# Cached keys of the sample stored with features on partitions: a two-layer decoder trunk on eight cores

**Profile.** One profiled execution on the slowest core, in us unless ns is written; L12 is line 12 of the kernel. 1 busy time (PEld: TensorE's weight loads), 2 busy tenths in 40 slices (PEclk: granted clock), 3 DMA queues, 4 the chain that ended last, 5 costly groups with the idle time before them and its releaser, 6 DMA issues.

```text
span 1919.7 us, 30986 instructions; the slowest of 8 cores (1911.9 to 1919.7 us)
## 1 busy us (share of the span) xinstructions
PE 1822.0 (95%) x11538; PEld 909.2 (47%) x11728; DVE 865.7 (45%) x1512; ACT 662.7 (35%) x1186; POOL 127.9 (7%) x187
## 2 busy tenths in 40 slices
PE   5899989998999999999999999999899999999996
PEld 3445445554444555444444444555444444444444
DVE  3454445555342242242387776555543314223246
ACT  2565747666311101101122213566632110110154
POOL 3000001010110000000100001000111000000000
PEclk8899989999999999999999999999999999999999
DMA  9853345445946552251350004344584524131013
GB/s 186 165 135 103 61 97 92 75 67 72 139 68 97 83 83 34 53 84 16 59 74 1 2 1 72 66 67 67 78 125 71 80 34 66 22 46 33 1 46 132
DMA packets 114336, 136.92 MB, mean 71 GB/s; under 512 B 8262, under 2 KB 78126, under 8 KB 114159
## 3 DMA queue, kind: packets, MB, share of 16 engines
q0 software_dynamic: 90640, 99.76, 35.0%
q1 hardware_dynamic: 21599, 32.96, 5.8%
q10 hardware_dynamic: 1952, 2.21, 0.4%
HBM read 212.67 MB, written 14.58 MB: 118 GB/s over the span
## 4 chain that ended last, share of the span: by engine, by line
PE 82%; DMA 5%; DVE 4%; issue 3%; ACT 3%; SPq 2%; POOL 0%; DVEq 0%; ACTq 0%; POOLq 0%
PE pb L704 76%; SPq L488 2%; DMA slots<-w_in_even 2%; PE pb L1156 2%; DMA W<-cv 1%; PE pb L951 1%; DVE hA L1938 1%; DMA W<-ck 1%; ACT hA L1456 1%; PE pb L1048 1%; DMA W<-W 1%; DMA KT<-x_p 1%; PE pb L1142 0%; PE pb L1176 0%; DVE hA L2337 0%
## 5 line engine op out<-in xcount | busy, mean ns | idle before, releaser
L704 PE MATMUL pb<-hA,slots 128*128 128x512 bf16 x4342 | 972.9, 381 | 21.8 <-DVE hA L1938 8.4
L704 PEld LDWEIGHTS pb<-hA,slots 128*128 128x128 bf16 x4456 | 433.0, 98 | 534.1 <-issue 33.4
L2232 DVE TENSOR_TENSOR W<-W,pb 128x512 bf16<-128x512 f32 x168 | 115.5, 688 | 477.3 <-PE pb L704 448.4
L1732 ACT ACTIVATE W<-pb 128x512 f32<-128x512 f32 x168 | 100.3, 597 | 661.6 <-PE pb L704 661.5
L704 PE MATMUL pb<-W,slots 128*128 128x512 bf16 (+1 forms) x1426 | 306.0, 373 | 7.5 <-DVE hA L2337 5.8
L2254 DVE TENSOR_TENSOR xT<-xT,pb 128x512 f32<-128x512 f32 (+1 forms) x264 | 174.4, 671 | 109.3 <-PE pb L704 109.0
L704 PEld LDWEIGHTS pb<-W,slots 128*128 128x128 bf16 x1456 | 141.4, 98 | 165.6 <-issue 8.5
L1938 DVE SCALAR_TENSOR_TENSOR hA<-xT,prm,W 128x512 bf16<-128x512 f32 x192 | 131.6, 746 | 54.3 <-ACT W L1479 54.3
L704 PE MATMUL pb<-slots 128*128 128x512 bf16 x497 | 111.0, 379 | 2.7 <-DVE xT L1956 1.9
L1956 DVE TENSOR_TENSOR xT<-xT,pb 128x512 f32<-128x512 f32 x128 | 83.5, 685 | 59.3 <-PE pb L704 59.3
L1456 ACT ACTIVATE hA<-xT 128x4096 bf16<-128x4096 f32 (+1 forms) x27 | 83.7, 3109 | 16.9 <-DVE xT L2254 11.0
(11 more groups left out here) (286 smaller groups left out, 1441.7 us busy)
## 6 DMA issues: line engine op xcount, KB each, us to landing
W<-ck POOLq DMA_DIRECT2D x32, 512.0 KB, 5.3
W<-cv POOLq DMA_DIRECT2D x32, 512.0 KB, 7.8
slots<-w_gate POOLq DMA_DIRECT2D x12, 768.0 KB, 10.2
slots<-w_up POOLq DMA_DIRECT2D x12, 768.0 KB, 14.5
slots<-w_down POOLq DMA_DIRECT2D x6, 1536.0 KB, 22.8
W<-W SPq DMA_DIRECT2D x96, 67.5 KB, 2.6
slots<-w_in_odd POOLq DMA_DIRECT2D x10, 512.0 KB, 10.2
slots<-wq_x POOLq DMA_DIRECT2D x8, 512.0 KB, 10.5
```

The costliest lines, as they stand in the source:

```text
L704: inst = p.e.matmul(out, lhsT=l, rhs=r, start=start and i == 0, stop=stop and i == n - 1)
L1732: p.e.activation(out=silu_buf(p), in_=bk(("g", l, f, t))[:, :], func=AF.Silu).then_inc(*T.tick("a_silu", (l, f, t), frees=("g", l, f, t)))
L2232: p.e.tensor_tensor(out=act[:, f - g_first(g), t, :], in0=silu_buf(p), in1=bk(("u", l, f, t))[:, :], op=ALU.mult).then_inc(*T.tick("v_act" ...
```

**Starting point.**

| what | value |
|---|---|
| time of the profiled execution | 1925.97 us |
| its span, slowest core | 1919.7 us |
| timed runs | 1925.97, 2093.61, 2220.91 us |
| spans of the cores | 1911.9 to 1919.7 us |
| granted TensorE clock, mean of each core | 0.981 to 0.984 |
| PE, DVE, ACT, POOL busy | 95%, 45%, 35%, 7% |
| chain of waits, by engine | PE 82%, DMA 5%, DVE 4%, issue 3%, ACT 3% |
| chain of waits, transposes of the keys (L1156) | 2% |
| chain of waits, key loads (W<-ck) | 1% |
| key loads W<-ck: number, size on chip, issue to landing | 32, 512 KB, 5.3 us |
| value loads W<-cv | 32, 512 KB, 7.8 us |
| memory read and written | 212.67 MB, 14.58 MB |

**Reference program.**

```python
def _cross_attn(h, k, v, wq, wo):          # sample: t = 1, k and v = cache_mem_k/v[layer]
    n, t, _ = h.shape
    q = (h @ wq).reshape(n, t, X_HEADS, X_HEAD_DIM)                 # 4 heads of 256
    s = jnp.einsum('nthd,nmhd->nhtm', q, k).astype(jnp.float32) * (X_HEAD_DIM ** -0.5)
    a = jax.nn.softmax(s, axis=-1).astype(v.dtype)
    o = jnp.einsum('nhtm,nmhd->nthd', a, v).reshape(n, t, D_MODEL)
    return o @ wo
...
        h = _rmsnorm(x, W['norm_x'][layer])
        x = x + _cross_attn(h, mem_k[layer], mem_v[layer], W['wq_x'][layer], W['wo_x'][layer])
        h = _rmsnorm(x, W['norm_ffn'][layer])
        x = x + _swiglu(h, W['w_gate'][layer], W['w_up'][layer], W['w_down'][layer])
```

**Modification.** The cached keys are laid out in kernel(), on the host, as [feature in block, block, memory token]. A load brings them straight in the form that the scores need, with 8 KB in a row for each partition. The transposes, their evictions on ScalarE and VectorE and their semaphores go. A step of the generator now waits for the load of sequence n and multiplies it; key loads rotate through the three buffers that the values use, and the buffer of sequence n is waited for until the scores of n-3 are done. The values are laid out so that a partition's two rows lie side by side. In the second layer the third key load waits for the mixer's last output, as its buffer overlaps the mixer's.

```diff
-    ck = din("ck", [2, NS, 256, D]); cv = din("cv", [2, NS, 256, D])
+    ckt = din("ckt", [2, NS, 128, 8, 256]); cv = din("cv", [2, NS, 128, 2, D])
...
         KV = [av(W, o, [128, 2, D], BF16) for o in (30720, 34816, 22528)]
-        KTs = av(W, 22528, [128, 8, 256], BF16)
+        KTs = [av(W, o, [128, 8, 256], BF16) for o in (30720, 34816, 22528)]
...
+        def cache_buf(kind, n):
+
+            return (n if kind == "k" else NS + n) % 3
+
         def pool_cache(p, layer, kind, n):
+            r = cache_buf(kind, n)
             if kind == "k":
-                if n >= 2:
-                    p.wait_ge("m_skt", (layer, n - 2))
-                src, r = ck, n % 2
+                if n >= 3:
+                    p.wait_ge("m_ss", (layer, n - 3))
+                dst, src = KTs[r], ckt
             else:
-                if n < 2:
-                    p.wait_ge("m_skt", (layer, 14 + n))
-                elif n == 2:
-                    p.wait_ge("m_ss", (layer, NS - 1))
-                else:
-                    p.wait_ge("m_so", (layer, n - 3))
-                src, r = cv, n % 3
-            p.e.dma_start(out=KV[r], in_=src[layer, n].rearrange("(c p) f -> p c f", p=128)).then_inc(*T.land("d_kv%d" % r, (kind, layer, n)))
+                p.wait_ge(*(("m_so", (layer, n - 3)) if n >= 3 else ("m_ss", (layer, NS - 3 + n))))
+                dst, src = KV[r], cv
+            p.e.dma_start(out=dst, in_=src[layer, n]).then_inc(*T.land("d_kv%d" % r, (kind, layer, n)))
...
             if l == 0:
                 p.wait_ge("m_tok", "pb")
-                pool_cache(p, l, "k", 0)
-                pool_cache(p, l, "k", 1)
+                for n in range(3):
+                    pool_cache(p, l, "k", n)
                 p.wait_ge("m_out", ("m0", 3, 7))
                 pool_w(p, Wo, wo_x[l], 0, 1024, "d_wo", l)
             else:
...
                 for n in range(2):
                     pool_cache(p, l, "k", n)
-            for n in range(2, NS):
+                p.wait_ge("m_out", ("m1", 3, 7))
+                pool_cache(p, l, "k", 2)
+            for n in range(3, NS):
                 pool_cache(p, l, "k", n)
...
-            def scores(n):
-
-                p.wait_ge("a_skt", (l, n))
-                p.wait_ge("v_skt", (l, n))
+            p.wait_ge("v_qm", l)
+            bs = p.bank(("ss", l), hold=True)
+            e.matmul(pb[bs][:, 0:256], lhsT=zrow[0:1, 0:128], rhs=zrow, start=True, stop=False)
+            for n in range(NS):
+                r = cache_buf("k", n)
+                p.wait_ge("d_kv%d" % r, ("k", l, n))
                 for dc in range(2):
                     for h in range(4):
-                        i = e.matmul(pb[bs][32 * h:32 * h + 16, 0:256], lhsT=qm[:, 2 * h + dc, n * NS:(n + 1) * NS], rhs=KTs[:, 2 * h + dc, :],
+                        i = e.matmul(pb[bs][32 * h:32 * h + 16, 0:256], lhsT=qm[:, 2 * h + dc, n * NS:(n + 1) * NS], rhs=KTs[r][:, 2 * h + dc, :],
                                      start=False, stop=n == NS - 1 and dc == 1, tile_position=(0, 32 * h))
                 i.then_inc(*T.tick("m_ss", (l, n)))
-            for n in range(NS):
-                if n == 1:
-                    p.wait_ge("v_qm", l)
-                    bs = p.bank(("ss", l), hold=True)
-                    e.matmul(pb[bs][:, 0:256], lhsT=zrow[0:1, 0:128], rhs=zrow, start=True, stop=False)
-                if n:
-                    scores(n - 1)
-                p.wait_ge("d_kv%d" % (n % 2), ("k", l, n))
-                for mc in range(2):
-                    b = p.bank(("skt", l, n, mc))
-                    for ec in range(8):
-                        i = e.transpose(out=bf(b)[:, ec * 128:(ec + 1) * 128], in_=KV[n % 2][:, mc, ec * 128:(ec + 1) * 128], identity=ident_b[:])
-                    i.then_inc(*T.tick("m_skt", (l, n, mc)))
-                T.tick("m_skt", (l, n), 0)
                 yield
-            scores(NS - 1)
-            yield
...
             for n in range(NS):
-                if n:
-                    p.wait_ge("m_ss", (l, n - 1))
-                p.wait_ge("m_skt", (l, n, 0))
-                e.activation(out=KTs[:, :, 0:128], in_=bf(T.bank_of["skt", l, n, 0]).rearrange("p (a t) -> p a t", t=128), func=AF.Copy).then_inc(
-                    *T.tick("a_skt", (l, n), frees=("skt", l, n, 0)))
                 yield
...
-        m["ck"] = f(np.asarray(inp["cache_mem_k"])[:, s].reshape(2, NS, 256, D))
-        m["cv"] = f(np.asarray(inp["cache_mem_v"])[:, s].reshape(2, NS, 256, D))
+        m["ckt"] = f(np.asarray(inp["cache_mem_k"])[:, s].reshape(2, NS, 256, 8, 128).transpose(0, 1, 4, 3, 2))
+        m["cv"] = f(np.asarray(inp["cache_mem_v"])[:, s].reshape(2, NS, 2, 128, D).transpose(0, 1, 3, 2, 4))
```

More of the change, by code:

```diff
@@ L56 @@
     "m_prm", "m_mem", "m_hist", "m_kv", "m_x", "m_rms", "m_even", "m_conv", "m_ln", "m_pool", "m_out", "m_tok", "m_kt",
-    "m_q", "m_s", "m_pt", "m_o", "m_skt", "m_ss", "m_sp", "m_so", "m_sot", "m_g", "m_u", "m_d", "m_oddu", "m_v", "m_gate", "m_odd", "m_y", "m_kv1", "m_kt1",
+    "m_q", "m_s", "m_pt", "m_o", "m_ss", "m_sp", "m_so", "m_sot", "m_g", "m_u", "m_d", "m_oddu", "m_v", "m_gate", "m_odd", "m_y", "m_kv1", "m_kt1",
     "a_mem", "a_stg", "a_x", "a_sq", "a_ln", "a_rstd", "a_sig", "a_zb", "a_cab", "a_csq", "a_lnt", "a_lny", "a_pooly", "a_tok", "a_kt",
-    "a_q", "a_p", "a_pt", "a_o", "a_skt", "a_sexp", "a_sot", "a_silu", "a_u", "a_vr", "a_vs", "a_gc", "a_ysq", "a_yr", "a_kv1",
+    "a_q", "a_p", "a_pt", "a_o", "a_sexp", "a_sot", "a_silu", "a_u", "a_vr", "a_vs", "a_gc", "a_ysq", "a_yr", "a_kv1",
     "v_const", "v_prm", "v_hist", "v_h", "v_ht", "v_add", "v_zh", "v_za", "v_sconv", "v_lnt", "v_lny", "v_pool", "v_pooled", "v_zbh",
-    "v_max", "v_rec", "v_pn", "v_qm", "v_skt", "v_smax", "v_spn", "v_pm", "v_act", "v_vst", "v_vn", "v_vt", "v_vb", "v_yg", "v_sg", "v_gd",
+    "v_max", "v_rec", "v_pn", "v_qm", "v_smax", "v_spn", "v_pm", "v_act", "v_vst", "v_vn", "v_vt", "v_vb", "v_yg", "v_sg", "v_gd",
     "v_dc", "v_dy", "v_ys", "v_y", "v_kt1", "v_vp1",
@@ L1172, in pe_attn_sample @@
                 p.wait_ge("v_pm", l)
-                p.wait_ge("d_kv%d" % (n % 3), ("v", l, n))
+                r = cache_buf("v", n)
+                p.wait_ge("d_kv%d" % r, ("v", l, n))
                 for mc in range(2):
                     for h in range(4):
-                        i = e.matmul(pb[bo][32 * h:32 * h + 16, 0:256], lhsT=Pm[:, mc, h, n * NS:(n + 1) * NS], rhs=KV[n % 3][:, mc, h * 256:(h + 1) * 256],
+                        i = e.matmul(pb[bo][32 * h:32 * h + 16, 0:256], lhsT=Pm[:, mc, h, n * NS:(n + 1) * NS], rhs=KV[r][:, mc, h * 256:(h + 1) * 256],
                                      start=n == 0 and mc == 0, stop=n == NS - 1 and mc == 1, tile_position=(0, 32 * h))
@@ L2203, in dve_attn_sample @@
             for n in range(NS):
[L2204 to L2208, removed]
                 yield
```

**Estimate beforehand.** The prediction took TensorE to bound the cross-attention stages. From 1926 us it subtracted 32 for the transposes and 1 for shorter softmax chains, giving 1893 us, between 1878 and 1908.

**Effect.** The edit hardly moved the run time (-0.45%).

The kernel takes 1915.9 us against 1925.4 before; the ratio is 0.9955, with a 95% interval of 0.9938 to 0.9972. The gain is clear of noise, but it is 9.5 us where 33 were forecast, and the time lies above the forecast range (1878 to 1908).

The account below looks back on a forecast made before the run.

Parts of the forecast that it names:

- The sum 1926 - 32 - 1: Whole kernel: 1926 us less 32 for transposes off TensorE and 1 for shorter softmax chains gives 1893 us, 1.7 per cent less.
- TensorE sets the pace, and the transposes lie in its own queue: Cross-attention stage of each layer: TensorE busy 173.8 of 184 and 187.8 of 200 us; the transposes' cost all in its queue.
- about 32 us: 512 transposes taken off TensorE: true cost between 29 us by starts of groups and 34.2 us by busy time.
- I count 1: Evictions off ScalarE (32.8 us) and VectorE (22.1 us) shorten softmax chains feeding TensorE: at most a few us, 1 counted.
- only as a risk: Prompt's softmax: TensorE, no longer padded by transposes, may arrive too early and wait, so less comes back; no size given.
- I expect no new wait: Key loads: 5.3 us median landing, about 7 us of other work between samples, three buffers, so no new wait.
- The rival to the slower side: Key loads need 13 us beside the output weights' load; TensorE stands 2 us or more for each of 32: about 1960 us; chance 0.04.

**Why the prediction was wrong.**

The main cause: the change also took one step out of TensorE's program and out of no other engine's, and that cost 16 to 23 us of a gain of about 25 to 29. The prediction did not see it.

- **The sum 1926 - 32 - 1 holds no wait at the sample's own softmax: the step that failed.** It put what the order between the engines costs at nothing, without a reason. The prediction looked for new waits at the loads and at the prompt's softmax, and not there. The engines take the sample's work from generators, each with steps of its own to count. The diff's last `-yield` made TensorE's generator one step shorter, so that its demand for the softmax came one step earlier, while VectorE and ScalarE kept their 16 steps and made the softmax in the very step in which it was now asked for. TensorE then stood 8.1 us for the softmax and 6.0 us for the probabilities, over two layers. With one empty step put back into TensorE's generator, or one taken out of each of the other two, the changed kernel took 1894.7 (the shorter two times of three; 1909.3 the third) and 1898.8 us instead of 1915.9, and both waits were gone; the kernel before with the step taken out of TensorE's generator took 1946.9 instead of 1923.8 us, and had them (7.1 and 6.0 us). So the cause is shown from both sides.
- **The two waits of 14.1 us are not the whole cost of the lost step.** Behind the 4.46 us stop of the first layer the granted clock was 0.74 over 12 us, and the 48 matmuls up to the next stop took 11.0 us (433.99 to 444.99). In the kernel before, 8 transposes, 8 score matmuls and 32 of the output projection took 8.8 us there (445.45 to 454.26), with 0.25 us of waiting among them. The wait for values also grew, from 0 to 2.4 us on the cores of the kernel before to 2.8 to 8.0 us; it did so in the kernel before with the step taken out too (1.9 to 6.8 us), and not in the changed kernel with the step put back (0 to 2.8 us), so it comes with the lost step and not with the new loads. Against this, the wait for the prompt's hA from VectorE fell from 8.2 to 0.7 us. How the 16 to 23 us split among these is not shown: with the step put back the span of core 5 fell by 13.3 us, about 9 of them idle and 4 busy time, and that of the median core by 19.4 us.

TensorE's busy time and clock around that stop, changed kernel, core 1: the first row holds the stop, the second what came behind it (window, length, PE, PEld, DVE, ACT, POOL, clock, share and GB/s of the DMA):

```profile
425.00:433.00 8.00, 4.07 (x19) 1.67 (x17) 5.40 (x13) 1.72 (x8) 0.00 (x0) 0.97 0.65 93
433.00:445.00 12.00, 11.45 (x50) 5.91 (x50) 4.95 (x11) 4.75 (x10) 0.00 (x0) 0.74 0.00 1
```

- **"TensorE sets the pace, and the transposes lie in its own queue": right.** Put back alone, with nothing that reads or evicts their result, the 512 transposes made the kernel 16 to 21 us slower.
- **That they cost about 32 us, between 29 by distance of starts and 34 by busy time: too large.** Their own time on TensorE was 27 us (21 to 30 by core), near the 29 us, and below the 34.2 us of busy time: spans of neighbouring matmuls overlap. The Trainium skill, "TensorE: Matmul & The Clock Gate", section "Wait — 56ns, not 53.3ns?", gives 55.6 ns from start to start for 128 columns at full clock; by an estimate from that page 512 cost 28.5 us. The trace agrees: the instructions behind a group of 16 transposes started 0.91 us after it. The Trainium skill, "Perfetto Trace Analysis", section "Identifying the Most-Contended Engine", calls matmul busy time no good measure of how close a kernel is to roofline, because pipelined instructions look smaller in the trace. Here it also misled as a price, but to the other side: 34.2 us of busy time for 27 us of the engine. The other 6 to 11 us were given back: without the transposes TensorE comes to the prompt's own handovers sooner, and on core 5 its idle time grows by 8.0 us, some 6 of them at such handovers. The prediction named this only as a risk and put nothing into the sum for it.
- **"I count 1" for the evictions: too small, as far as is known.** The changed kernel with the transposes put back and TensorE's step in place is 8.3 us faster than the kernel before (ratio 0.9960, 0.9945 to 0.9975), with the same matmuls on TensorE. The waits for ScalarE in the prompt's softmax fall from 7.2 to 1.9 us, that is 5.3 us, which would be most of it; how much of that reaches the end is argued, not shown. Whether the direct loads or the scores that come a step earlier have a part was not tried.
- **"I expect no new wait", said of the key loads: right.** No core shows a wait for keys. The rival to the slower side, loads that hold TensorE up by 2 us or more each, did not come: their median landing was 5.3 to 5.4 us by core before and 5.2 to 6.3 us after.

The differences between the runs add up as follows: 1923.8 less 8.3 for evictions, loads and the earlier scores, less 16 to 21 for the transposes, plus 16 to 21 for the lost step, is 1915.5. It could not come out otherwise, as the last two terms are both taken against the same two kernels. It says that the lost step cost as much as taking the transposes away gave, and that this is a coincidence of two unlike causes. Even without the lost step the forecast would have been near for a wrong reason in part: 1894.7 to 1898.8 us against 1893 forecast, with the transposes put too high by 11 to 16 us and the rest too low by about 7.

**What to carry to other kernels.**

When engines with programs of their own keep step by counting, every `yield` is part of the schedule: a step taken out of one must be taken out of all. The first thing to check in such a diff is, for each handover, in which step of its own generator the producer makes the value and in which step the consumer asks for it, both counted from the common start. The steps within one generator do not tell: here TensorE kept its one filler between the last scores and the demand. Price a removed group by the distance of starts, not by busy time, and then subtract the idle time that it covered: here 34.2 us by busy time were 29 by starts, 27 less of TensorE's total busy time, and 16 to 21 of the kernel's time. Where a gain stays out, list the engine's waits of both kernels side by side; two rows that exist in only one of them (8.1 and 6.0 us) pointed at the cause, and putting the step back showed it.

**What the runs showed of the hardware.**

A stop of TensorE can cost more than its length. In the changed kernel (core 1), after TensorE had idled for 4.46 us, 32 matmuls of 512 columns took 8.44 us instead of the 7.07 of a like group before the stop, with a granted clock of 0.74 over the 12 us around them, that is in part at the lower level of 1.2 GHz. Not every stop did so: behind the next one, of 2.98 us, the granted clock was 1.00 over 25 us. The page "TensorE: Matmul & The Clock Gate" of the Trainium skill, section "What's actually happening", says that the throttled state is the default and that activity releases it. This trace agrees in so far as the clock was low behind idle time and back at 1.00 after 12 us of nearly unbroken work.

Halving the number of rows of a load did not make it land sooner. With 8 KB in a row for each partition instead of twice 4 KB, for keys and values, the packets of one core fell from 114,336 to 106,137 and GpSimd's busy time for one issue of a key load from 705 to 528 ns. But the shortest landing of 512 KB of keys stayed at 5.0 to 5.1 us on seven cores (on core 4 it was 5.1 before and 6.1 after), and the median was 5.2 to 6.3 us by core against 5.3 to 5.4.

The issue of a key load on core 1, before and after: duration ns min/median/max, first and last start, count.

```profile
L636 POOL DMA_DIRECT2D W<-ck x32: 696/705/727, 287.4 to 1333.8; - x32
...
DMA to landing us min/median/max: 5.1/5.4/12.7
```

```profile
L636 POOL DMA_DIRECT2D W<-ckt x32: 528/528/563, 286.6 to 1303.4; - x32
...
DMA to landing us min/median/max: 5.1/6.0/12.1
```
